# Router stage of a hybrid decoder layer: tile 0's router work between the pieces of the output product, token norm on ScalarE, first gather into two banks

## The chip, the cores and the metric

The kernel runs on one core of one Trainium2 chip. The metric is the device time of one execution in microseconds (us); of several executions the median counts. The engines are TensorE (PE in the profile; PEld is its weight load), VectorE (DVE), ScalarE (ACT), GpSimd (POOL) and SyncE (SP), which issues most of the DMAs. They run their own instruction streams and wait for each other through semaphores.

## What is computed

One decoder layer for 256 tokens of 1024 channels in float32: three token mixers (windowed attention, an RWKV-7 recurrence, cross-attention into 256 memory tokens), a gated sum of the three (`merged`), an output product, and a feed-forward part of 32 experts of which each token uses four. The change touches only the passage from the output product to the first expert:

```python
x = x + merged @ w_out                      # the output product
h = x * rsqrt(mean(x * x) + eps) * norm_ffn # the token norm
logits = h @ router_w + router_b            # 32 logits per token
top_val, top_idx = top_k(logits, 4)
gate = softmax(top_val)
# expert e, for the tokens that chose it:
u = h[tok] @ w1[e] + b1[e]                  # w1[e]: 1024 x 2048
act = clamped_swiglu(u)
y[tok] += gate * (act @ w2[e] + b2[e])      # w2[e]: 1024 x 1024
x = x + y
```

## The kernel before

**Tiling.** The 256 tokens are two tiles of 128 (index `t`), the 1024 channels eight blocks of 128 (`kc`) or two halves of 512 columns (`half`). All eight PSUM banks serve in turn until the experts begin: `claim` takes the next bank and waits until the one used eight claims earlier has been emptied, `done` says that it is filled, `filled` and `drained` wait for one or the other.

**Order.** Each engine's program is written out stage by stage from a list (`ORDER`), whose last stage is `wo`, the output product. What follows (the rest of the router stage) is written by hand on each engine. Nothing is reordered by a scheduler: an engine that waits holds up all that stands behind it in its own stream.

**The router stage on TensorE.** The output product is four products (`t`, `half`) of eight matmuls each (L753). After product (1, 0) come eight transposes of tile 0's `x` (`turn_x`, L441), after product (1, 1) tile 0's logits (`logits`, L772), then four transposes of the expert bias b1 (L790), tile 1's transposes and tile 1's logits, and three small matmuls (L796 to L799) that count, for each token and expert, how many earlier tokens chose the same expert: the rank. Then two gathers (L812) multiply the normalized tokens `xn` by a one-hot matrix `G`, which puts the tokens of the first two experts into columns: one gather for channels 0 to 511, the other for 512 to 1023, both through the same bank `XG`, so that the second waits until the first has been emptied into `xgT`. Two transposes of the gate weights (L885) follow, and the first expert's matmuls (L849).

**The router stage on VectorE.** It adds each finished product to `x` (L1206), empties the transposes with the norm's gain (`turned_x`, L976), picks the four best experts of a tile in a chain of eleven small instructions (`choose`, L1220 to L1232), writes the normalized tokens `xn` of both tiles (L1266, four instructions, times 1/rms and times the gain of each channel), copies b1 (L1270), chooses for tile 1, computes ranks (L1275, L1277) and the one-hot matrix (L1252), the gate weights (L1282 to L1290), and empties the gathers (L1297).

**ScalarE and GpSimd** compute 1/rms of each tile: a sum of squares (L1412) and two small instructions on GpSimd (L1649, L1651). ScalarE then computes the exponentials for the gate weights (L1598).

**The expert weights.** SyncE loads them in pieces of 2 MB, six to an expert (four of w1, two of w2), through eight slots. The first six pieces are issued when the slots' earlier contents are done with, pieces 3 and 6 only when the last output product (1, 1) is complete, since their slots hold `w_out`. Piece 8 goes to slot 0 and waits until the first expert's first quarter (16 matmul passes on slot 0) is done, and so on around the slots (`load_piece`, L1772).

Of the kernel before, what the change touches and what calls it, by code (L numbers as in the profile page):

```python
# [37 lines left out]
ACT = mybir.ActivationFunctionType  # L38
AX = mybir.AxisListType.X

P = 128
# [116 lines left out]
def build(nc, A, out):  # L158
    ctx = ExitStack()
    with ctx:  # L160
# [47 lines left out]
        flagi = sb("flagi", [P, 1], I32)  # L208
        small = sb("small", [P, NT, 8])
# [189 lines left out]
        ffn_gain = EA[:, 7, :]  # L399
# [8 lines left out]
        def _(pe):  # L408
# [336 lines left out]
            def wo(_):  # L745
                pe.wait_ge(S("merged_ready"), (NG - 1) * KC)
                for t in range(NT):
                    for half in range(2):
                        pe.wait_ge(S(f"wo_landed{half}"), 16)
                        w = wo_slots[half]  # L750
                        bank = claim("wo", t, half)
                        for kc in range(KC):
                            ins = mm(bank[:, :], merged[:, kc, t * P:(t + 1) * P], w[:, kc * W:(kc + 1) * W],  # L753
                                     start=(kc == 0), stop=(kc == KC - 1))
                        done(ins, "wo")

                        if t:
                            (turn_x, logits)[half](t - 1)

            def turn_x(t):  # L760

                for half in range(2):
                    drained(pe, "wo", t, half)
                turn_tile("nT", x, t)

            def logits(t):
                for half in range(2):
                    drained(pe, "nT", t, half)
                pe.wait_ge(S("late_landed"), 16 * 6)
                bank = claim("rl", t)  # L770
                for kc in range(KC):
                    ins = mm(bank[:, 0:E], hnT[:, kc, t * P:(t + 1) * P], rw[:, kc, :], start=(kc == 0), stop=(kc == KC - 1))  # L772
                done(ins, "rl")
# [11 lines left out]
            bank = claim("b1")  # L785
            turned_b1 = b1raw.rearrange("r (q p j) -> r q j p", j=RUN2, p=P)
            for q in range(4 // RUN2):
                for i in range(RUN2):
                    c = q * RUN2 + i
                    ins = nc.tensor.transpose(bank[:, c * P:(c + 1) * P], turned_b1[:, q, i, :], ident)  # L790
            done(ins, "b1")
            turn_x(NT - 1)
            logits(NT - 1)
            pe.wait_ge(S("sel_ready"), NT)
            bank = claim("rk", 0)
            done(mm(bank[:, 0:E], cc("earlier"), sel[:, 0, :], start=True, stop=True), "rk")  # L796
            bank = claim("rk", 1)
            mm(bank[:, 0:E], cc("ones"), sel[:, 0, :], start=True, stop=False)
            done(mm(bank[:, 0:E], cc("earlier"), sel[:, 1, :], start=False, stop=True), "rk")  # L799

# [3 lines left out]
            def gather(r, g, e):  # L804
                
                half = e % 2
                reached(pe, "xg_evac", r * HALVES + GROUP * g + e + 2)
                if half == 0:
                    pe.wait_ge(S("G_ready"), r * PAIRS_E + 2 * g + e // 2 + 2)
                for kc in range(4 * half, 4 * half + 4):  # L810
                    for t in range(NT):
                        ins = mm(XG[:, kc % 4 * 2 * CAP:(kc % 4 + 1) * 2 * CAP], xn[:, t, kc * P:(kc + 1) * P], G[:, t, :],  # L812
                                 start=(t == 0), stop=(t == NT - 1))
# [20 lines left out]
            def expert(r, g, j):  # L834
# [42 lines left out]
            def serve(r):  # L877
                pe.wait_ge(S("xg_evac"), r * HALVES)
                for half in range(2):
                    gather(r, 0, half - 2)  # L880
                if isinstance(r, int):

                    pe.wait_ge(S("gate_ready"), NT)
                    for t in range(NT):
                        ins = nc.tensor.transpose(GB[:, t * P:(t + 1) * P], Gw[:, t, :], ident)  # L885
                    ins.then_inc(S("gate_turned"), 1)
# [17 lines left out]
        def _(dve):  # L904
# [296 lines left out]
            def wo(_):  # L1201
                for t in range(NT):
                    for half in range(2):
                        ps = filled(dve, "wo", t, half)
                        s = slice(half * W, (half + 1) * W)
                        drain(tt(x[:, t, s], x[:, t, s], ps[:, :], ALU.add), "wo")  # L1206
                        if t:
                            (turned_x, choose)[half](t - 1)

            def turned_x(t):  # L1210
                turned_tile("nT", "norm_ffn", hnT, t)
# [38 lines left out]
            def one_hot(e):  # L1250
                for t in range(NT):
                    ins = tt(G[:, t, :].rearrange("p (e c) -> p e c", c=CAP), rep(cc("iota"), 2),  # L1252
                             each(rank[:, t, bass.ds(e, 2)], CAP), ALU.is_equal)
                ins.then_inc(S("G_ready"), 1)


            turned_x(NT - 1)
            for t in range(NT):
                dve.wait_ge(S("rstd_ready"), NORMS.index(("ffn", t)) + 1)
                drained(dve, "wo", t, 1)  # L1260
                dve.wait_ge(S("late_landed"), 16 * 6)

                for j in range(RUN1):
                    def by_run(row):
                        return row.rearrange("q (k p j) -> q k j p", j=RUN1, p=P)[:, :, j, :]
                    ins = stt(xn[:, t, :].rearrange("q (k j p) -> q k j p", j=RUN1, p=P)[:, :, j, :], by_run(x[:, t, :]),  # L1266
                              rst[:, 4 + t:5 + t], by_run(ffn_gain), ALU.mult, ALU.mult)
                ins.then_inc(S("xn_ready"), 1)
            ps = filled(dve, "b1")
            drain(v.tensor_copy(b1T.rearrange("p (q r j) -> p q j r", j=RUN2, r=P),  # L1270
                                ps[:, :].rearrange("p (q j r) -> p q j r", j=RUN2, r=P)), "b1")
            choose(NT - 1)
            for t in range(NT):
                ps = filled(dve, "rk", t)
                drain(stt(rank[:, t, 0:E], ps[:, 0:E], UNSEL, sel[:, t, :], ALU.add, ALU.mult), "rk")  # L1275
                drained(dve, "rk", t)
                link(ts(rank[:, t, 0:E], rank[:, t, 0:E], -UNSEL, None, ALU.add))  # L1277
            one_hot(0)
            for t in range(NT):

                dve.wait_ge(S("lexp_ready"), t + 1)
                link(tt(gate[:, t, 0:E], eqs[:, t, :], sel[:, t, :], ALU.mult))  # L1282
                link(v.tensor_reduce(flag[:, t:t + 1], gate[:, t, 0:E], AX, ALU.add))
                link(v.reciprocal(flag[:, t:t + 1], flag[:, t:t + 1]))
                link(ts(gate[:, t, 0:E], gate[:, t, 0:E], flag[:, t:t + 1], None, ALU.mult))
                v.tensor_copy(Gw[:, t, :].rearrange("p (h c) -> p h c", h=2)[:, :, 0:E], rep(gate[:, t, 0:E], 2)).then_inc(S("gate_ready"), 1)
# [612 lines left out]
```

## Time and profile before

| | |
|---|---|
| time, median of 3 runs | 1441.06 us (1439.89 to 1444.09) |
| the profiled execution, its own time | 1442.26 us |
| its span in the profile | 1440.5 us |
| PE busy | 1305.8 us, 91% |
| DVE busy | 501.0 us, 35% |
| ACT busy | 286.9 us, 20% |
| chain that ended last | PE 56%, DMA 30%, DVE 10% |
| expert weights loaded | 192 pieces of 2 MB |

The span has two parts. Up to about 461 us the mixers run and TensorE is the engine that is busy; from there to the end come the output product, the router stage and the 32 experts, in which the DMA engines carry about 428 GB/s almost without a pause. The chain that ended last follows TensorE and VectorE through the router stage and the first experts, and the expert weights from 733 us on. PE's share is an average over both parts and does not say what holds either of them.

### The profile page before, as it was taken

How to read it: one execution, taken by the hardware profiler on the slowest of the kernel's cores; microseconds unless marked ns; L12 is line 12 of the kernel's file. 1: busy time of each engine (PE TensorE's matmuls, PEld its weight loads, DVE VectorE, ACT ScalarE, POOL GpSimd, SP SyncE). 2: the span in 40 equal slices, each digit the busy share in tenths (PEclk: the TensorE clock that was granted, in tenths of full speed). 3: DMA queues.
4: the chain of work that ended last, by engine and by line, in shares of the span. 5: the costliest groups of instructions: out<-in, count | busy, mean ns of one | idle time of the engine just before them, and what ended most of it. 6: DMA issues, size and time to landing. Idle time of an engine off the chain costs nothing.

```text
span 1440.5 us, 20242 instructions
## 1 busy us (share of the span) xinstructions
PE 1305.8 (91%) x8265; PEld 714.1 (50%) x8265; DVE 501.0 (35%) x899; ACT 286.9 (20%) x585; POOL 70.3 (5%) x115
## 2 busy tenths in 40 slices
PE   5999998989899899999999889889998989888996
PEld 5847887877798443433433333333333333333332
DVE  4575445555753332322322232123221231213212
ACT  4534335433431110100100110001000110001000
POOL 0011123212000000000000000000000000000000
PEclk9999999999999999999999999999999999999998
DMA  9323333313157969999999999999999999999994
GB/s 288 118 81 125 118 119 117 118 60 118 60 175 269 403 277 429 427 427 428 427 429 428 427 429 428 429 428 429 429 427 429 429 429 429 429 429 427 428 429 196
DMA packets 69380, 465.26 MB, mean 323 GB/s; under 512 B 5678, under 2 KB 25864, under 8 KB 44616
## 3 DMA queue, kind: packets, MB, share of 16 engines
q1 hardware_dynamic: 67796, 462.48, 78.6%
q10 hardware_dynamic: 1524, 1.93, 0.5%
q8 instruction: 43, 0.70, 0.2%
q14 instruction: 17, 0.14, 0.0%
HBM read 463.35 MB, written 1.05 MB: 322 GB/s over the span
## 4 chain that ended last, share of the span: by engine, by line
PE 56%; DMA 30%; DVE 10%; issue 2%; ACT 1%; POOL 1%; DVEq 0%; ACTq 0%; SPq 0%; POOLq 0%
DMA ring<-in_exp_w 29%; PE bank L849 16%; PE bank L872 10%; PE bank L553 4%; PE bank L741 3%; PE bank L451 3%; PE bank L452 3%; PE bank L453 3%; PE bank L466 2%; PE bank L468 2%; PE bank L467 2%; PE bank L753 2%; DVE EA L1328 2%; PE bank L824 2%; DVE x L1303 1%
## 5 line engine op out<-in xcount | busy, mean ns | idle before, releaser
L849 PE MATMUL bank<-ring,merged 128*64 128x512 f32 x1536 | 341.5, 594 | 31.6 <-DMA ring<-in_exp_w 31.0
L1303 DVE TENSOR_TENSOR x<-x,bank 128x512 f32<-128x512 f32 x132 | 84.5, 681 | 679.6 <-PE bank L824 679.6
L849 PEld LDWEIGHTS bank<-ring,merged 128*64 128x64 f32 x1536 | 107.9, 137 | 260.2 <-issue 194.4
L872 PE MATMUL bank<-ring,EA 128*64 128x512 f32 x768 | 170.1, 595 | 24.0 <-DVE EA L1342 24.0
L1390 ACT ACTIVATE A<-bank 128x512 f32<-128x512 f32 x90 | 52.4, 598 | 478.0 <-PE bank L849 455.3
L924 DVE TENSOR_TENSOR w_lo<-ring,w_hi 128x1024 fp32r<-128x1024 f32 x78 | 97.0, 1252 | 93.0 <-ACT w_hi L1390 92.8
L872 PEld LDWEIGHTS bank<-ring,EA 128*64 128x64 f32 x768 | 53.5, 137 | 139.3 <-issue 108.5
L1390 ACT ACTIVATE w_hi<-ring 128x1024 fp32r<-128x1024 f32 x78 | 81.9, 1056 | 109.0 <-PE bank L468 67.9
L451 PE MATMUL bank<-h_hi,w_hi 128*128 128x256 f32 x304 | 91.5, 301 | 4.4 <-DVE w_lo L924 4.4
L1390 ACT ACTIVATE EA<-bank 128x512 f32<-128x512 f32 (+1 forms) x75 | 36.6, 492 | 290.5 <-PE bank L872 245.0
L452 PE MATMUL bank<-h_lo,w_hi 128*128 128x256 f32 x304 | 87.1, 287 | 0.0
L453 PE MATMUL bank<-h_hi,w_lo 128*128 128x256 f32 x304 | 87.1, 286 | 0.0
L824 PE MATMUL bank<-EA 64*128 64x512 f32 x264 | 74.5, 641 | 2.1 <-DVE x L1303 1.4
L812 PE MATMUL bank<-EA,xn 128*128 128x128 f32 x544 | 67.9, 279 | 2.0 <-DVE EA L1252 1.2
L812 PEld LDWEIGHTS bank<-EA,xn 128*128 128x128 f32 x544 | 64.9, 196 | 2.3 <-issue 1.3
L849 PE MATMUL bank<-PY,merged 128*64 128x512 f32 x256 | 58.0, 595 | 7.5 <-DMA PY<-in_exp_w 7.5
L466 PE MATMUL bank<-w_hi,h_hi 128*128 128x512 f32 x160 | 63.7, 398 | 0.0
L467 PE MATMUL bank<-w_lo,h_hi 128*128 128x512 f32 x160 | 62.4, 390 | 0.0
L468 PE MATMUL bank<-w_hi,h_lo 128*128 128x512 f32 x160 | 62.3, 390 | 0.0
L451 PEld LDWEIGHTS bank<-h_hi,w_hi 128*128 128x128 f32 x304 | 59.6, 196 | 5.5 <-issue 4.8
L849 PE MATMUL bank<-A,merged 128*64 128x512 f32 x256 | 58.0, 594 | 4.5 <-DMA A<-in_exp_w 4.5
L452 PEld LDWEIGHTS bank<-h_lo,w_hi 128*128 128x128 f32 x304 | 59.6, 196 | 0.5
(253 smaller groups left out, 1359.4 us busy)
## 6 DMA issues: line engine op xcount, KB each, us to landing
ring<-in_exp_w SPq DMA_DIRECT2D x144, 2048.0 KB, 31.8
PY<-in_exp_w SPq DMA_DIRECT2D x24, 2048.0 KB, 32.3
A<-in_exp_w SPq DMA_DIRECT2D x24, 2048.0 KB, 30.8
ring<-in_w_in SPq DMA_DIRECT2D x39, 1024.0 KB, 5.2
ring<-in_w_branch SPq DMA_DIRECT2D x6, 1024.0 KB, 5.4
ring<-in_w_mem_kv SPq DMA_DIRECT2D x4, 1024.0 KB, 5.2
A<-in_w_out SPq DMA_DIRECT2D x1, 2048.0 KB, 8.0
ring<-in_w_out SPq DMA_DIRECT2D x1, 2048.0 KB, 8.5
```

The lines of the kernel that those rows point to most:

```text
L451: mm(bank[:, 0:T], hi[:, kc, :], h_hi[:, kc, :], start=(kc == 0), stop=False)
L452: mm(bank[:, 0:T], hi[:, kc, :], h_lo[:, kc, :], start=False, stop=False)
L453: ins = mm(bank[:, 0:T], lo[:, kc, :], h_hi[:, kc, :], start=False, stop=(kc == KC - 1))
L466: mm(bank[:, :], h_hi[:, kc, ts_], hi[:, k, :], start=(kc == 0), stop=False)
L467: mm(bank[:, :], h_hi[:, kc, ts_], lo[:, k, :], start=False, stop=False)
L812: ins = mm(XG[:, kc % 4 * 2 * CAP:(kc % 4 + 1) * 2 * CAP], xn[:, t, kc * P:(kc + 1) * P], G[:, t, :], start=(t == 0), stop=(t == NT - 1))
L824: mm((C0, C1)[half][:, :], GTw[s, t * P:(t + 1) * P], ysb[s, :], start=True, stop=True).then_inc(S("c_filled"), 1)
L849: ins = mm(bank[hs, :], xgT[:, j // 2, kc, j % 2 * CAP:(j % 2 + 1) * CAP], w[:, row * 2 * D + c * W:row * 2 * D + (c + 1) * W], start=(kc ...
L872: ins = mm(YB[hs, :], actT[:, (2 * c + s) * CAP:(2 * c + s + 1) * CAP], w[:, c * D + half * W:c * D + (half + 1) * W], start=(s + c == 0), ...
L924: tt(part_quarter(w_lo, q), raw_quarter(dve, q), part_quarter(w_hi, q).bitcast(F32), ALU.subtract).then_inc(S("w_lo_ready"), 1)
L1303: tt(x[:, t, s], x[:, t, s], (C0, C1)[half][:, :], ALU.add).then_inc(S("c_added"), 1)
L1390: return a.activation(o, i, ACT.Copy)
```

## The change

Four things are done together.

1. **Order of the router stage.** Each product of the output product can now be made in two pieces. Tile 0's transposes come after product (0, 1) and after product (1, 0), the transposes of b1 after those; product (1, 1) is cut in half, and between its halves stand tile 0's logits and the first half of tile 1's transposes. Tile 1's logits come in two groups of four. The rank matmuls of tile 0 are no longer behind tile 1's choice.
2. **Token norm.** `xn` is written by ScalarE (a copy times 1/rms, two instructions per tile, each behind the tile's sum of squares) and no longer holds the gain. The gain is applied when a gather is emptied: `gathered` multiplies by `ffn_gain`, eight values per partition, instead of copying. Its load changes from a broadcast of 4 KB rows (512 KB) to 512 runs of two floats (4 KB).
3. **First gather.** The second half goes into bank `TU`, so it does not wait for the first to be emptied. The expert waits for the first half of `xgT` ahead of its first quarter of matmuls and for the second half ahead of its third.
4. **Gate weights.** They are computed on VectorE after the first two gathers are emptied (`weigh`), and transposed on TensorE between the second and the third quarter of the first expert.

TensorE, from product (1, 0) to the first gather, before. L753 is the output product, L441 transposes `x`, L772 the logits, L790 the transposes of b1, L796 to L799 the ranks, L812 the gather:

```order
L753 MATMUL bank<-A,merged 128x512 x7
...
L441 MATMUL bank<-const,x 128x128 [waits gz_drained]
L441 MATMUL bank<-const,x 128x128 x3
L753 MATMUL bank<-ring,merged 128x512 [waits pj_drained,wo_landed1]
L753 MATMUL bank<-ring,merged 128x512 x7
L772 MATMUL bank<-EA,A 128x32 [waits late_landed,gz_drained,hT_drained]
...
L790 MATMUL bank<-const,EA 128x128 [waits pj_drained]
...
L441 MATMUL bank<-const,x 128x128 [waits wo_drained]
...
L772 MATMUL bank<-EA,A 128x32 [waits late_landed,wo_drained,hT_drained]
...
L796 MATMUL bank<-EA,const 128x32 [waits hT_drained,sel_ready]
```

And now. L751 is the output product, L783 transposes `x`, L793 b1, L800 the logits, L767 to L778 the ranks, L827 the gather:

```order
L793 MATMUL bank<-const,EA 128x128 [waits pj_drained,late_landed]
...
L751 MATMUL bank<-ring,merged 128x512 x3
L800 MATMUL bank<-EA,A 128x32 [waits hT_drained,pj_drained]
L800 MATMUL bank<-EA,A 128x32 x7
L783 MATMUL bank<-const,x 128x128 [waits wo_drained]
L783 MATMUL bank<-const,x 128x128 x3
L751 MATMUL bank<-ring,merged 128x512 [waits wo_landed1]
L751 MATMUL bank<-ring,merged 128x512 x3
L767 MATMUL bank<-EA,const 128x32 [waits wo_drained,sel_ready]
...
L778 MATMUL bank<-EA,const 128x32 [waits sel_ready]
L827 MATMUL bank<-EA,xn 128x128 [waits rk_drained,hT_drained,rl_drained,xn_ready,G_ready,wo_drained,b1_drained]
```

Tile 0's logits, b1 and half of tile 1's transposes have moved ahead of the end of product (1, 1); behind it stand the other half, tile 1's logits and the ranks, and the gather now waits for `xn_ready`.

VectorE, from the add of product (1, 1) to the first one-hot matrix, before. L1206 adds a product, L1220 to L1232 are `choose`, L976 empties transposes, L1266 writes `xn`, L1270 copies b1, L1275 and L1277 are the ranks, L1252 the one-hot matrix:

```order
L1206 TENSOR_TENSOR x<-x,bank 128x512 [waits wo_filled]
L1220 SCALAR_TENSOR_TENSOR EA<-bank,rst,EA 128x32 [waits rstd_ready,rl_filled,zero_ready,late_landed]
...
L976 TENSOR_TENSOR A<-bank,vecT 128x4x128 [waits hT_filled] x2
L1266 SCALAR_TENSOR_TENSOR xn<-x,rst,EA 128x4x128 [waits late_landed,wo_drained,rstd_ready]
...
L1270 COPY EA<-bank 128x4x128 [waits b1_filled]
L1220 SCALAR_TENSOR_TENSOR EA<-bank,rst,EA 128x32 [waits rstd_ready,rl_filled,zero_ready,late_landed]
...
L1275 SCALAR_TENSOR_TENSOR EA<-bank,EA 128x32 [waits rk_filled]
...
L1252 TENSOR_TENSOR EA<-const,EA 128x128 [waits dve_step]
```

And now (L1222 adds, L1255 empties transposes, L1242 to L1250 are ranks and one-hot matrix of one tile, L1265 begins `choose`):

```order
L1255 TENSOR_TENSOR A<-bank,vecT 128x4x128 [waits hT_filled]
L1222 TENSOR_TENSOR x<-x,bank 128x512 [waits wo_filled]
L1255 TENSOR_TENSOR A<-bank,vecT 128x4x128 [waits hT_filled]
L1242 SCALAR_TENSOR_TENSOR EA<-bank,EA 128x32 [waits rk_filled]
L1244 TENSOR_SCALAR EA<-EA 128x32 [waits rk_drained]
L1250 TENSOR_TENSOR EA<-const,EA 128x128 [waits dve_step]
L1265 SCALAR_TENSOR_TENSOR EA<-bank,rst,EA 128x32 [waits rstd_ready,rl_filled,zero_ready,late_landed]
...
L1242 SCALAR_TENSOR_TENSOR EA<-bank,EA 128x32 [waits rk_filled]
```

Between the add of product (1, 1) and tile 1's choice there is one instruction that empties transposes and three of tile 0's ranks; tile 0's choice, the other half, b1 and `xn` are gone from there.

The diff, cut to what the orders above do not show:

```diff
@@ TensorE
             def gather(r, g, e):
                 half = e % 2
-                reached(pe, "xg_evac", r * HALVES + GROUP * g + e + 2)
+                bank = TU if e == -1 else XG
+                if e != -1:
+                    reached(pe, "xg_evac", r * HALVES + GROUP * g + e + 2)
...
@@ TensorE, expert(r, g, j)
-                pe.wait_ge(S("xg_evac"), r * HALVES + GROUP * g + j // 2 * 2 + 2)
                 reached(pe, "act_ready", k)
                 for s in range(4):
+                    if s % 2 == 0:
+                        pe.wait_ge(S("xg_evac"), r * HALVES + GROUP * g + j // 2 * 2 + 1 + s // 2)
+                    if isinstance(k, int) and k == 0 and s == 2:
+                        pe.wait_ge(S("gate_ready"), NT)
+                        for t in range(NT):
+                            ins = nc.tensor.transpose(GB[:, t * P:(t + 1) * P], Gw[:, t, :], ident)
+                        ins.then_inc(S("gate_turned"), 1)
...
@@ TensorE, serve(r)
+                if isinstance(r, int):
+                    pe.wait_ge(S("xn_ready"), NT)
                 for half in range(2):
                     gather(r, 0, half - 2)
-                if isinstance(r, int):
-
-                    pe.wait_ge(S("gate_ready"), NT)
...
@@ VectorE, gathered(r, g, e)
-                v.tensor_copy(dst, src).then_inc(S("xg_evac"), 1)
+                tt(dst, src, each(ffn_gain[:, 4 * half:4 * half + 4], 2 * CAP), ALU.mult).then_inc(S("xg_evac"), 1)
@@ VectorE, serve(r)
                 if isinstance(r, int):
+                    weigh()
                     dve.wait_ge(S("gate_turned"), 1)
@@ ScalarE
                 squares(("ffn", t), 4 + t, 1, lambda j: x[:, t, :], lambda j: EA[:, 4 + t, :])
+                act.wait_ge(S("rstd_ready"), NORMS.index(("ffn", t)) + 1)
+                for j in range(RUN1):
...
+                    ins = a.activation(xn[:, t, :].rearrange("q (k j p) -> q k j p", j=RUN1, p=P)[:, :, j, :], by_run(x[:, t, :]),
+                                       ACT.Copy, scale=rst[:, 4 + t:5 + t])
+                ins.then_inc(S("xn_ready"), 1)
@@ SyncE
-            sp.dma_start(ffn_gain, A["norm_ffn"].to_broadcast([P, D])).then_inc(S("late_landed"), 16)
+            sp.dma_start(ffn_gain.rearrange("p (k j) -> p k j", j=RUN1), A["norm_ffn"].rearrange("o (k p j) -> p (o k) j", p=P, j=RUN1),
+                         allow_slow_non_contiguous=True).then_inc(S("late_landed"), 16)
```

## Rows read from the trace of the kernel before

**Rows 1.** Windows: us, busy PE, PEld, DVE, ACT, POOL, PEclk, DMA share, GB/s.

```profile
539.00:1410.00 871.00, 798.32 (x3946) 308.24 (x3942) 217.01 (x420) 84.17 (x150) 0.00 (x0) 1.00 1.01 428
...
535.00:539.00 4.00, 4.00 (x21) 1.30 (x19) 0.00 (x0) 0.60 (x1) 0.00 (x0) 1.00 1.01 385
```

**Rows 2.** Timeline of SyncE's DMA issues, start and length in us.

```profile
455.20 4.10 SPq L1816 DMA_DIRECT2D EA<-in_router_b  x1
461.02 2.33 SPq L1772 DMA_DIRECT2D ring<-in_exp_w  x5
...
490.56 0.33 SPq L1772 DMA_DIRECT2D ring<-in_exp_w  x1
...
514.95 23.72 SPq L1772 DMA_DIRECT2D ring<-in_exp_w  x6
```

**Rows 3.** Windows of half a microsecond in the router stage, columns as in rows 1.

```profile
493.50:494.00 0.50, 0.15 (x2) 0.00 (x0) 0.43 (x4) 0.29 (x1) 0.00 (x0) 1.00 1.01 393
...
497.00:497.50 0.50, 0.50 (x5) 0.50 (x4) 0.50 (x2) 0.00 (x0) 0.00 (x0) 0.50 0.92 360
...
504.50:505.00 0.50, 0.50 (x4) 0.50 (x4) 0.43 (x4) 0.00 (x0) 0.00 (x0) 0.50 0.00 0
...
507.00:507.50 0.50, 0.50 (x5) 0.45 (x3) 0.09 (x1) 0.00 (x0) 0.00 (x0) 0.78 0.00 0
...
515.50:516.00 0.50, 0.50 (x4) 0.14 (x2) 0.00 (x0) 0.00 (x0) 0.00 (x0) 1.00 1.31 262
```

**Rows 4.** The chain that ended last, 482 to 526 us: start, length, what.

```profile
482.79 0.87 PE bank L441 x8
...
490.53 1.72 PE bank L772 x16
...
492.38 0.26 DVE EA L1220
...
495.13 0.68 DVE A L976
495.81 2.65 DVE xn L1266 x4
...
499.26 0.24 DVE EA L1220
...
501.46 0.64 PE bank L796 x2
...
502.53 0.44 PE bank L799 x2
...
503.07 0.20 DVE EA L1275
...
503.51 0.50 DVE EA L1252 x2
...
504.15 3.50 PE bank L812 x16
...
511.26 13.95 PE bank L849 x64
```

**Rows 5.** Timeline of VectorE: start, length, instruction, idle time before it.

```profile
490.56 0.69 DVE L1206 TENSOR_TENSOR x<-x,bank 128x512 f32<-128x512 f32 x1 [5.86 <-PE bank L753]
...
505.98 0.22 DVE L1287 TENSOR_REDUCE flag<-EA 128x1 f32<-128x68 f32 x1
```

**Rows 6.** Timelines of ScalarE and GpSimd.

```profile
491.34 1.06 ACT L1412 ACTIVATE EA<-x 128x1024 f32<-128x1024 f32 x1 [13.46 <-DVE x L1206]
...
492.85 0.55 POOL L1651 TENSOR_TENSOR rst<-ssq,negh 128x1 f32<-128x1 f32 x1
```

**Rows 7.** Timeline of TensorE, a gather inside the first expert.

```profile
527.13 1.95 PE L812 MATMUL bank<-EA,xn 128*128 128x128 f32 x16
```

**Rows 8.** DMA: a queue (packets, MB, share of 16 engines); an issue, us to landing.

```profile
q10 hardware_dynamic: 1524, 1.93, 0.5%
...
EA<-in_norm_ffn SPq DMA_DIRECT2D x1, 512.0 KB, 8.9
```

More of the change, by code:

```diff
@@ L208, in build @@
         flagi = sb("flagi", [P, 1], I32)
+        ffn_gain = sb("ffn_gain", [P, KC])
         small = sb("small", [P, NT, 8])
@@ L398, in build @@
         usb = A1[:, 0, :]
-        ffn_gain = EA[:, 7, :]
         hnT = A1[:, 0:2, :].rearrange("p a (b t) -> p (a b) t", t=T)
@@ L746, in wo @@
                 pe.wait_ge(S("merged_ready"), (NG - 1) * KC)
[L747 to L758, printed above, removed]
@@ L760, in turn_x, with product @@
-            def turn_x(t):
-                for half in range(2):
[L763 to L768, printed above, removed]
-                pe.wait_ge(S("late_landed"), 16 * 6)
-                bank = claim("rl", t)
-                for kc in range(KC):
+                def product(t, half, kcs, bank):
+                    pe.wait_ge(S(f"wo_landed{half}"), 16)
+                    for kc in kcs:
+                        ins = mm(bank[:, :], merged[:, kc, t * P:(t + 1) * P], wo_slots[half][:, kc * W:(kc + 1) * W],
+                                 start=(kc == 0), stop=(kc == KC - 1))
+                    return ins
@@ new lines, in wo @@
+                for half in range(2):
+                    done(product(0, half, range(KC), claim("wo", 0, half)), "wo")
+                turn_x(0, 0)
+                done(product(1, 0, range(KC), claim("wo", 1, 0)), "wo")
+                turn_x(0, 1)
+                turn_b1()
+                last = claim("wo", 1, 1)
+                product(1, 1, range(KC // 2), last)
+                logits(0, range(KC), claim("rl", 0))
+                turn_x(1, 0)
+                done(product(1, 1, range(KC // 2, KC), last), "wo")
@@ new lines, in wo @@
+                pe.wait_ge(S("sel_ready"), 1)
+                done(mm(claim("rk", 0)[:, 0:E], cc("earlier"), sel[:, 0, :], start=True, stop=True), "rk")
+                later = claim("rk", 1)
+                mm(later[:, 0:E], cc("ones"), sel[:, 0, :], start=True, stop=False)
+                turn_x(1, 1)
+                bank = claim("rl", 1)
+                logits(1, range(KC // 2), bank)
+                logits(1, range(KC // 2, KC), bank)
+                pe.wait_ge(S("sel_ready"), NT)
+                done(mm(later[:, 0:E], cc("earlier"), sel[:, 1, :], start=False, stop=True), "rk")
@@ L782, in _ @@
                     stages[st](arg)
[L785 to L799, printed above, removed]
             for kind, idx in in_bank[-8:]:
@@ L1251, in one_hot @@
                 for t in range(NT):
-                    ins = tt(G[:, t, :].rearrange("p (e c) -> p e c", c=CAP), rep(cc("iota"), 2),
-                             each(rank[:, t, bass.ds(e, 2)], CAP), ALU.is_equal)
+                    ins = hot(e, t)
                 ins.then_inc(S("G_ready"), 1)
[L1257 to L1286, printed above, removed]
```

92 lines of the change are left out of this document (72 added, 20 removed).

## The prediction

> **What bounds the kernel now.** I read the windows first. From 539 us to 1410 us the DMA engines carry 428 GB/s at a share of 1.01, while PE is busy for 798 of 871 us [rows 1]: in the expert part the stream of weights sets the end, and PE has 73 us to spare. So only what moves this stream counts. SyncE's issues say when it runs: the first six pieces go out from 461.02, pieces 3 and 6 at 490.56, when product (1, 1) is done, and then nothing until 514.95 [rows 2]. The half-microsecond windows show that the stream is empty in between: 0 GB/s in 504.5 to 505.0, data again in 515.5 to 516.0 [rows 3]. Piece 8 waits for the first quarter of the first expert, so the question is when that quarter ends. It is 514.95 now; every microsecond by which it comes earlier is one off the end, as long as the first eight pieces have landed by then. The chain of waits shows what lies ahead of it: product (1, 1) ends at 490.53, the first expert starts at 511.26 [rows 4], 20.73 us in which PE waits for VectorE much of the time. The first quarter then takes 514.95 - 511.26 = 3.69 us.
>
> **The change part by part.** I write the new path from 490.53 to the end of that quarter.
>
> Added ahead of the end of product (1, 1): four transposes of b1, tile 0's logits, four transposes of tile 1. Eight transposes take 0.87, tile 0's logits 1.72 [rows 4], so 0.44 + 1.72 + 0.44 = 2.60. PE does not wait among them: product (1, 0)'s add and both of tile 0's empties end while the first half of product (1, 1) runs (3.4 us, half of the 6.87 between 483.66 and 490.53; 483.66 is the end of the transposes, 482.79 + 0.87). Product (1, 1) ends at 493.13, and pieces 3 and 6 are issued 2.6 us later.
>
> Behind it, each with its hand-over. The add of product (1, 1): 0.69 [rows 5] and 0.03, to 493.85. Half of tile 1's transposes: 0.44 and 0.06, to 494.35. Emptying them: 0.68 [rows 4] and 0.07, to 495.10. The last four logits matmuls, half of 1.72: to 495.96. The choice for tile 1: 499.26 to 501.46 is 2.20, and 0.13 for PE's hand-over (492.38 less the logits' end at 492.25), to 498.29. One rank matmul: 502.53 to 503.07 is 0.54, at the low clock; I keep that, to 498.83. Rank and one-hot matrix: 503.07 to 504.15 is 1.08, less one of the two one-hots, 0.25, so 0.83, to 499.66. The gather may start there.
>
> What left this path: tile 0's choice, half of the empties, the four `xn` instructions (2.65), b1's copy, tile 0's ranks, and the emptying between the gathers. Their cover: tile 0's choice runs on VectorE beside the second half of product (1, 1); b1's copy beside its first half; tile 0's ranks beside tile 1's logits. If `xn` were late the gain would go. Before, 1/rms of tile 1 was there at 492.85 + 0.55 = 493.40, 2.15 us after the add ended at 491.25 [rows 5, 6]; now that is 493.85 + 2.15 = 496.0. The trace has no `xn` on ScalarE. Its pass over 1024 columns takes 1.06 [rows 6]; VectorE's two instructions per tile take 1.33. Between once and twice the latter `xn` is ready from 497.1 to 498.7; I take 1.06, the same engine and width. Both ends lie ahead of 499.66, by 2.6 and by 1.0 us, so it costs nothing, and no gain comes of it either.
>
> The two gathers are 32 passes. This is the term that I know least. At the high clock 16 passes take 1.95 [rows 7], at the low one 3.50 [rows 4]: 3.9 or 7.0. The granted clock says why: PE falls quiet within 493.5 to 494.0, after 493.65, and from 497.0, 3.3 us later, the clock is 0.50, the 1.2 GHz level; it is back at 2.4 GHz within 507.0 to 507.5, some 3.1 us after the gather began at 504.15 [rows 3, 4]. I carry these two distances over. In the new order PE falls quiet at about 495.96 and has only one rank matmul until 499.66, so the clock should drop near 499.3 and return near 502.8. Then 3.1 us go at 0.219 per pass (14 passes), and 18 at 0.122 (2.2): 5.3 us, to 504.96. The Trainium skill ("TensorE: Matmul & The Clock Gate", Part 1) says that the point at which the clock comes back moves from one run of the same kernel to the next. By that the gather would cost anything between the two ends in one execution or another, 1433.4 to 1436.7 for the median, where the row gives one number; the one execution traced here can't show it.
>
> The first quarter starts 0.04 later and takes 3.69: to 508.69, against 514.95: 6.26 earlier. At the high clock throughout it is 0.2 for the rank matmul and 1.4 for the gather better, 507.1; at the low clock 1.7 worse, 510.4.
>
> Given back: the gate weights' transposes now stand between the first expert's quarters, two at 0.11, so 0.2. They count because piece 12 waits for the end of the first expert's fifth piece, and there the stream runs thin already: 385 against 428 GB/s in 535 to 539 [rows 1]. Their wait for `gate_ready` costs nothing: from the one-hots' end at 504.01 to the row at 505.98 the weights take 1.97 [rows 4, 5]; after the second gather is emptied (504.96 + 0.9) they are ready at 507.8, and PE comes to them after two quarters of 13.95 / 4 [rows 4], at 504.96 + 7.0 = 512.0. The emptying with the gain replaces a copy of 512 columns by a product of 512 columns: L976 does the same in 0.68, beside TensorE's work on the down-projection in every later expert, where it is off the path. The added wait in each expert falls into PE's spare 73 us. If that cover were gone, it would have to cost over 2 us per expert to show.
>
> The earlier end of the quarter is only worth something after the first fill. The stream is empty by 504.5 now; with pieces 3 and 6 issued 2.6 us later, by 507.1 at the latest. That is ahead of 508.69, so the fill does not bind; it caps the gain at about 8 us.
>
> Sum: 6.26 - 0.2 = 6.06, so 6.0. The profiled execution took 1442.26 (span 1440.5 and 1.8 around it) and would take 1436.2. It lies 1.2 above the median, so the median goes from 1441.06 to 1435.0.
>
> **The rivals.**
> 1. The low clock holds through both gathers: 6.06 - 1.7 = 4.36, the median at 1436.7. For it: the pause ahead of the gather is as long as the one after which the clock fell. Against it: the two gathers are now one stretch without a pause.
> 2. The clock never drops: 6.06 + 1.6 = 7.7, 1433.4. For it: PE works longer before its pause. Against: a pause of this kind dropped it before.
> 3. `xn` takes over the wait. It decides from 3.66 us per tile on (499.66 - 496.0), and each microsecond beyond costs one; at 9.7 us the gain is gone and the median stays at 1441. Against it: 1.06 for the same width. I also put here that the path is freed and something that the trace does not show takes its place.
> 4. Slower: the gain's load in runs of 8 bytes. It stands on SyncE's queue ahead of all expert weights, and b1's transposes now wait for it within the output product. The queue q10 took 0.5% of 16 times 1440.5 us for 1524 packets, 76 ns each [rows 8]; 512 runs over 16 engines are 2.4 us, against 1.2 us for the 512 KB that go away. The router bias's issue ended at 459.3 and the weights waited until 461.02 [rows 2], so 1.2 us more is hidden. The load was issued before 455.20 and took 8.9 [rows 2, 8], so it landed by 464.1, and b1 is due at 483.7: 19.6 us. It decides when a run costs 0.6 us: 32 per engine then take 19.6 us. At 1 us each they take 32, the output product waits 12.4, and 6.0 of gain leave 1447.4. The Trainium skill ("DMA: Bandwidth & Descriptors", Rules for kernel authors) warns of such a load: a strided last dimension becomes one descriptor per element, to be avoided. By that rule there are 1024 of them, and the deciding price halves to 0.3 us, still four times the row's 76 ns; no row of before shows such a load.
>
> **How the numbers follow.** The forecast, 1435.0, has 0.55, the low clock 0.17, the high clock 0.14, the third rival 0.09, the slower one 0.05. The range takes in both clock ends, 1433.4 and 1436.7, and about 1.2 us on either side, by which the profiled execution and the median differ: 1432.2 to 1438.0. That leaves out the last two rivals. A measurement of this kernel can tell about 0.3%, 4.3 us, from no change. Faster by more are the forecast, the high clock and half of rival 1: 0.77. Within 0.3%: the other half and the third rival, 0.18. Slower: 0.05.
>
> **What would show it.** In the profile after, SyncE's first issue behind pieces 3 and 6 comes some 47.7 us after the first piece's, where it was 514.95 - 461.02 = 53.9; product (1, 1) ends 2.6 us later against the start of the output product; the gather follows one-hot's end without a wait for `xn`; the granted clock is 0.5 in part of the gather; the stream of weights is as dense behind it, and its end moves by the same 6 us. I am wrong if the first issue moves by 6 and the end does not, if PE waits for `late_landed` or `xn_ready`, or if VectorE comes late to tile 1's transposes because tile 0's choice is still running.

## The result, and the profile after

| | before | changed |
|---|---|---|
| time, median of 11 runs each | 1442.85 us (1439.89 to 1444.19) | 1438.78 us (1436.51 to 1440.69) |
| ratio, with its 95% interval | 1 | 0.9967 (0.9958 to 0.9976) |
| the profiled execution, its own time | 1442.26 us | 1438.81 us |
| its span in the profile | 1440.5 us | 1436.9 us |
| first issue behind the fill, counted from the fill's first issue | 514.95 - 461.02 = 53.93 us | 510.39 - 461.87 = 48.52 us |

The change makes the kernel faster by 0.33%: 4.8 us by the ratio (3.5 to 6.1), 4.1 us by the two medians. The time is 3.8 us above the forecast of 1435.0 and 0.8 us outside its range.

The answers to [rows 2], SyncE's DMA issues in the changed kernel (start, length in us, line, what):

```profile
455.21 0.43 SPq L1844 DMA_DIRECT2D ffn_gain<-in_norm_ffn  x1
...
456.26 3.86 SPq L1847 DMA_DIRECT2D EA<-in_router_b  x1
461.87 2.35 SPq L1802 DMA_DIRECT2D ring<-in_exp_w  x5
...
494.06 0.33 SPq L1802 DMA_DIRECT2D ring<-in_exp_w  x1
...
510.39 24.24 SPq L1802 DMA_DIRECT2D ring<-in_exp_w  x6
```

Everything starts 0.85 us later here (461.87 against 461.02); the issue of `w_out`, ahead of every load that the change touches, is already 0.98 us later (453.25 against 452.27). Counted from there, the last pieces of the fill go out 2.65 us later than before, and the first issue behind the fill 5.41 us earlier. The last row matters as much as its start: the six issues of this row now spread over 24.24 us, where they took 23.72 [rows 2].

The answers to [rows 4], the chain that ended last, in order of time:

```profile
494.07 0.70 DVE x L1222
...
494.81 0.66 PE bank L783 x4
495.47 0.81 PE bank L800 x8
496.29 0.06 issue
496.35 1.06 PE bank L800 x8
...
497.54 0.26 DVE EA L1265
...
499.76 0.65 PE bank L775 x2
500.44 0.20 DVE EA L1242
...
500.88 0.30 DVE EA L1250
...
501.32 5.45 PE bank L827 x32
506.77 7.02 PE bank L870 x32
513.78 0.37 PE bank L862 x2
514.15 7.02 PE bank L870 x32
```

From the add of product (1, 1) at 494.07 to the first expert at 506.77 the chain now takes 12.70 us; before, from 490.56 [rows 5] to 511.26 [rows 4], it took 20.70. Against that stand the 2.67 us by which product (1, 1) ends later (494.05 - 461.87 against 490.53 - 461.02). Neither b1's copy nor `xn` stands in the chain any more. The two transposes of the gate weights (L862) do: they part the first expert's first half from its second.

The answers to [rows 3], half-microsecond windows with the columns of [rows 1]:

```profile
497.50:498.00 0.50, 0.00 (x0) 0.00 (x0) 0.42 (x2) 0.50 (x2) 0.00 (x0) 0.94 1.07 459
498.00:498.50 0.50, 0.00 (x0) 0.00 (x0) 0.43 (x4) 0.48 (x2) 0.00 (x0) 0.50 0.92 393
...
504.50:505.00 0.50, 0.50 (x5) 0.50 (x5) 0.00 (x0) 0.00 (x0) 0.00 (x0) 0.74 0.92 393
...
506.50:507.00 0.50, 0.50 (x5) 0.27 (x5) 0.19 (x1) 0.00 (x0) 0.00 (x0) 1.00 0.00 0
...
511.00:511.50 0.50, 0.50 (x6) 0.17 (x4) 0.00 (x0) 0.00 (x0) 0.00 (x0) 1.00 1.64 328
```

Two things can be read. The granted clock falls to 0.50, the 1.2 GHz level, within 0.6 us after TensorE went quiet at 497.41, and comes back within 504.5 to 505.0; by the mean of 0.74 in that window about 3.4 us after the gather began. And the stream is empty from 506.5 to 511.0; before it was empty by 504.5 and until 515.5 [rows 3]. It also stands nearly still from 493.0 to 495.0 now (33 GB/s and less), where before it ran on: pieces 3 and 6 are issued later. That pause lies within the fill and does not hold up the first issue, as the fill is in by 506.5.

The answers to [rows 1], the two windows behind the restart:

```profile
531.00:535.00 4.00, 4.00 (x22) 1.34 (x20) 0.00 (x0) 0.60 (x1) 0.00 (x0) 1.00 0.87 307
535.00:1406.00 871.00, 798.28 (x3946) 311.68 (x3942) 216.88 (x420) 84.16 (x150) 0.00 (x0) 1.00 1.01 428
```

The long stretch is as before, 428 GB/s for 871 us. The thin spot ahead of it has grown: 307 GB/s instead of 385. In time of a full stream that is (428 - 307) / 428 x 4 = 1.13 us lost, against 0.40 before: 0.73 us of the gain are given back here.

### The profile page after: what moved, and what is told of

It is laid out like the page before. It is cut to its first block, busy times and chain, and to the rows that moved or that the text cites. A ratio compares the mean times of both kernels' runs of the same rounds, so it can differ in the third digit from the quotient of the medians.

```text
span 1436.9 us, 20266 instructions
## 1 busy us (share of the span) xinstructions
PE 1306.0 (91%) x8265; PEld 716.8 (50%) x8265; DVE 499.0 (35%) x895; ACT 289.3 (20%) x589; POOL 70.5 (5%) x115
## 3 DMA queue, kind: packets, MB, share of 16 engines
q10 hardware_dynamic: 1524, 1.93, 0.4%
## 4 chain that ended last, share of the span: by engine, by line
PE 56%; DMA 30%; DVE 9%; issue 2%; ACT 1%; POOL 1%; DVEq 0%; ACTq 0%; SPq 0%; POOLq 0%
DMA ring<-in_exp_w 29%; PE bank L870 16%; PE bank L893 10%; PE bank L553 4%; PE bank L741 3%; PE bank L451 3%; PE bank L452 3%; PE bank L453 3%; PE bank L466 2%; PE bank L468 2%; PE bank L467 2%; PE bank L751 2%; DVE EA L1350 2%; PE bank L839 2%; DVE x L1325 1%
## 5 line engine op out<-in xcount | busy, mean ns | idle before, releaser
L827 PE MATMUL bank<-EA,xn 128*128 128x128 f32 x544 | 67.8, 279 | 0.9 <-DVE EA L1250 0.9
L827 PEld LDWEIGHTS bank<-EA,xn 128*128 128x128 f32 x544 | 65.0, 196 | 1.0 <-issue 1.0
```

Of the source, the lines that this page charges most:

```text
L827: ins = mm(bank[:, kc % 4 * 2 * CAP:(kc % 4 + 1) * 2 * CAP], xn[:, t, kc * P:(kc + 1) * P], G[:, t, :], start=(t == 0), stop=(t == NT - 1))
```

## The experiments

The prediction rests on two claims: that nothing but the restart of the weight stream sets the end, and that the restart's time is the sum of the steps ahead of it. The first three runs test the first claim, the next four take the sum apart, and the last two try an order beyond the change. All edits are made to the changed kernel. "First issue" is the issue behind the fill, counted from the fill's first one, in the one profiled execution of each kernel; "spread" is the length of the row that begins with it. Each kernel was timed beside the kernel before, whose median was 1442.95, 1442.79 and 1443.23 us over 25, 22 and 9 runs.

| kernel | median, us | runs | ratio to before (95%) | first issue, us | spread, us |
|---|---|---|---|---|---|
| before | 1442.85 | 11 | 1 | 53.93 | 23.72 |
| changed | 1438.78 | 11 | 0.9967 (0.9958 to 0.9976) | 48.52 | 24.24 |
| delay_first | 1445.08 | 10 | 1.0019 (1.0007 to 1.0031) | 55.34 | 24.24 |
| delay_fifth | 1445.76 | 10 | 1.0021 (1.0011 to 1.0030) | 48.50 | 31.30 |
| delay_fourth_expert | 1437.98 | 9 | 0.9965 (0.9955 to 0.9975) | 48.53 | 24.23 |
| warm | 1437.23 | 5 | 0.9961 (0.9947 to 0.9975) | 46.66 | 24.24 |
| norm_on_vector | 1439.94 | 7 | 0.9973 (0.9962 to 0.9985) | 49.02 | 24.24 |
| one_bank | 1439.42 | 10 | 0.9978 (0.9967 to 0.9989) | 49.54 | 24.24 |
| old_order | 1442.13 | 10 | 0.9992 (0.9980 to 1.0003) | 51.63 | 24.24 |
| early_gather | 1434.22 | 4 | 0.9936 (0.9919 to 0.9953) | 45.59 | 24.24 |
| early_split | 1436.74 | 6 | 0.9962 (0.9949 to 0.9974) | 46.92 | 24.24 |

### Which release does the end hang on?

The same 6.9 us of extra work for TensorE, eight matmuls on a bank that is free, is put in three places: ahead of the first quarter of the first expert, behind its fourth quarter, and behind the fourth quarter of the fourth expert.

```diff
@@ delay_first: TensorE, expert(r, g, j)
+            def idle_work(n, bank):
+                for _ in range(n):
+                    mm(bank[:, :], ident, x[:, 0, 0:W], start=True, stop=True)
...
+                if isinstance(k, int) and k == 0:
+                    idle_work(8, U0)
                 for s in range(4):
@@ delay_fifth instead, behind the four quarters (k == 3 in delay_fourth_expert)
                     piece_used(ins, j, s)
+                if isinstance(k, int) and k == 0:
+                    idle_work(8, YB)
                 scatter(n, 0)
```

In the kernel with the delay in the fourth expert, TensorE also waits for the bank to be emptied first.

> Eight extra matmuls of 128x512 (0.86 us each in the output product, 6.9 us together) ahead of the first expert's first quarter, into a bank that the quarter then overwrites. Both theories (the end of the weights' stream follows the releases of piece 8 and of piece 12; or that of piece 8 alone): the first issue behind the fill comes 6.9 us later, and so does the end, about 1438.8 + 6.9 = 1445.7 us. If the stream has slack behind its restart, the end moves by less.

> The same eight matmuls behind the first expert's fourth quarter: pieces 8 to 11 are released as in the changed kernel, piece 12 some 6.9 us later. Theory of two releases: the stream runs dry around 531 us, already thin there in the changed kernel (307 GB/s over 4 us), and the end moves by 6 to 6.9 us, to about 1445. Rival, only the first release counts: no change, 1438.8.

> The same eight matmuls behind the fourth expert's fourth quarter. By the issue times of the changed kernel's trace and 4.9 us per piece the stream lags the releases there by some 7.6 us. Theory of two releases: the delay is hidden, 0 to 0.5 us. Rival, that PE's own time counts in every expert: plus 6.9.

Measured against the changed kernel: +6.3 us, +7.0 us, -0.8 us. SyncE's issues of delay_first, then of delay_fifth:

```profile
459.10 2.52 SPq L1809 DMA_DIRECT2D ring<-in_exp_w  x5
...
514.44 24.24 SPq L1809 DMA_DIRECT2D ring<-in_exp_w  x6
```

```profile
461.50 2.48 SPq L1809 DMA_DIRECT2D ring<-in_exp_w  x5
...
510.00 31.30 SPq L1809 DMA_DIRECT2D ring<-in_exp_w  x6
```

In delay_first the first issue comes 6.8 us later and everything follows. In delay_fifth the first issue does not move at all (48.50), and the time grows just as much: the row is 7.06 us longer. SyncE's fifth issue of the row by itself, before, in the changed kernel and in delay_fifth:

```profile
534.91 0.33 SPq L1772 DMA_DIRECT2D ring<-in_exp_w  x1
```

```profile
530.87 0.33 SPq L1802 DMA_DIRECT2D ring<-in_exp_w  x1
```

```profile
537.54 0.33 SPq L1809 DMA_DIRECT2D ring<-in_exp_w  x1
```

Counted from the row's first issue it comes after 19.96, 20.48 and 27.54 us. This is piece 12, the one that the prediction names. A window of delay_fifth, and one of delay_fourth_expert:

```profile
532.00:538.00 6.00, 5.14 (x24) 1.65 (x26) 4.03 (x8) 0.38 (x1) 0.00 (x0) 1.00 0.00 0
```

```profile
600.00:640.00 40.00, 39.14 (x188) 16.98 (x184) 10.86 (x22) 4.63 (x8) 0.00 (x0) 1.00 1.01 429
```

For 6 us the stream of delay_fifth stands at 0 GB/s, nearly as long as the delay. In the fourth expert the stream runs at 429 GB/s through the same delay, and the time does not grow (the -0.8 us lie inside the intervals).

So the end hangs on two releases, not on one. The arithmetic behind it is short: the row's first four pieces are 4 x 2048 KB, which at 428 GB/s take 19.6 us, and the fifth goes out 20.48 us after the first, when the stream has just run dry; before it went out after 19.96. (The row's length, 24.24, holds one more issue and is longer by a constant.) Each microsecond that this distance grows is lost like a microsecond of the first issue. By the fourth expert a reserve has gathered, and there TensorE's spare time hides 6.9 us.

### What the low clock costs

Two matmuls of 512 columns, 1.7 us at the 0.86 each of the output product (in the trace they are busy for 1.96), go into the pause in which TensorE waits for tile 1's choice.

```diff
@@ TensorE, ahead of the last rank matmul
                 logits(1, range(KC // 2, KC), bank)
+                for _ in range(2):
+                    mm(TU[:, :], ident, x[:, 0, 0:W], start=True, stop=True)
                 pe.wait_ge(S("sel_ready"), NT)
```

> Two extra matmuls of 128x512 (1.7 us) behind tile 1's logits, in the pause of 2.35 us in which PE waits for tile 1's choice, into a bank that is free then. If that holds the clock at its high level through the gathers, these take 3.9 us instead of 5.45 and the rank matmul 0.2 less: the first issue 1.5 to 1.8 us earlier, the end as much, about 1437.2. If the clock falls nevertheless: no change.

The gather in TensorE's timeline of this kernel (start, length, line, what, count, idle time before it), and the windows of the pause and of the gather:

```profile
500.38 3.81 PE L829 MATMUL bank<-EA,xn 128*128 128x128 f32 x32 [0.92 <-DVE EA L1252]
```

```profile
497.00:500.00 3.00, 1.89 (x6) 0.68 (x4) 2.25 (x14) 2.48 (x5) 0.00 (x0) 1.00 1.02 434
500.00:504.00 4.00, 3.62 (x32) 3.65 (x32) 0.93 (x2) 0.00 (x0) 0.00 (x0) 1.00 1.00 426
```

The clock stays at 1.00, the gather takes 3.81 us instead of 5.45, the first issue comes 1.86 us earlier and the median is 1.55 us lower. The intervals of the two ratios overlap, so the time alone would not settle it; the rows do. The low clock costs this kernel about 1.9 us on the path, 1.64 of it in the gather.

### What each part of the change is worth

Three kernels each take one part back: the token norm on VectorE, both first gathers through the bank `XG`, the order of TensorE and VectorE as it was (with the norm on ScalarE, the two banks and the late gate weights kept).

```diff
@@ norm_on_vector: VectorE; xn's instructions are gone from ScalarE, normed(t) is two products x times 1/rms
                 ranks(0)
+                normed(0)
+                normed(1)
                 choose(1)
@@ one_bank: TensorE, gather(r, g, e)
-                bank = TU if e == -1 else XG
-                if e != -1:
-                    reached(pe, "xg_evac", r * HALVES + GROUP * g + e + 2)
+                bank = XG
+                reached(pe, "xg_evac", r * HALVES + GROUP * g + e + 2)
@@ old_order: TensorE (VectorE alike)
-                last = claim("wo", 1, 1)
-                product(1, 1, range(KC // 2), last)
+                done(product(1, 1, range(KC), claim("wo", 1, 1)), "wo")
                 logits(0, range(KC), claim("rl", 0))
+                turn_b1()
                 turn_x(1, 0)
-                done(product(1, 1, range(KC // 2, KC), last), "wo")
-                pe.wait_ge(S("sel_ready"), 1)
+                turn_x(1, 1)
+                logits(1, range(KC), claim("rl", 1))
+                pe.wait_ge(S("sel_ready"), NT)
```

> The changed kernel with the token norm undone: VectorE writes xn (times 1/rms, the gain still applied when a gather is emptied) between tile 0's ranks and tile 1's choice. VectorE is idle there for 0.70 us; four instructions take 2.1 to 2.65 us. Theory: they lie on the path to the first release, first issue 1.5 to 2 us later, about 1440.5. Rival, that the norm was hidden anyway: no change, 1438.8.

> The changed kernel with both first gathers through one bank again. The second waits for the emptying of the first, about 0.75 us. Theory: first issue 0.7 us later, the end hardly to be told apart, 1439.5. Rival, that the pause also costs clock: up to 2 us.

> The changed kernel with the old order of products, transposes, logits, choices and ranks on TensorE and VectorE; norm on ScalarE, two banks and late gate weights stay. The old path to the gather without the four xn instructions: 1.0 to 1.5 us longer than the new one. Theory: first issue 1 to 1.5 us later, about 1440. Rival, that the order is the main part of the gain: 3 us or more, 1442.

The first issue comes 0.50, 1.02 and 3.11 us later than in the changed kernel. Only the last is resolved in the time as well: old_order is 3.35 us above the changed kernel and can't be told from the kernel before. Rows of the three, in this order; first VectorE's `xn` in norm_on_vector, then TensorE's gathers in one_bank, then the end of the router stage on TensorE in old_order:

```profile
496.60 1.67 DVE L1248 TENSOR_SCALAR xn<-x,rst 128x512 f32<-128x512 f32 x4
```

```profile
499.16 3.62 PE L826 MATMUL bank<-EA,xn 128*128 128x128 f32 x16 [0.92 <-DVE EA L1249]
503.56 2.05 PE L826 MATMUL bank<-EA,xn 128*128 128x128 f32 x16 [0.78 <-DVE merged L1318]
```

```profile
496.77 2.19 PE L796 MATMUL bank<-EA,A 128*128 128x32 f32 x16 [2.31 <-DVE A L1251]
501.34 0.63 PE L767 MATMUL bank<-EA,const 128*128 128x32 f32 x2 [2.37 <-DVE EA L1272]
...
503.74 6.10 PE L823 MATMUL bank<-EA,xn 128*128 128x128 f32 x32 [0.92 <-DVE EA L1246]
```

- **Norm on VectorE.** I expected 1.5 to 2 us, as `xn` cost 2.65 before [rows 4]. Without the gain in it the four instructions take 1.67, part of that in time in which VectorE was idle anyway, and the gather is 0.3 us shorter (5.15). It comes to 0.50. The expectation missed mainly because the part's old price belonged to another instruction, a product with the gain; the shorter gather was not foreseen either.
- **One bank.** The pause of 0.78 between the gathers is back, and the two take 3.62 + 2.05 = 5.67 instead of 5.45. Expected 0.7 us, found 1.02.
- **Old order.** Expected 1 to 1.5 us, found 3.11. TensorE waits 2.31 us for the emptied transposes and runs all 16 logits passes behind them; tile 1's choice ends 1.62 us later, counted from the fill's first issue, although product (1, 1) ends 2.67 us earlier. Three rank matmuls and two one-hot matrices are 0.84 more, and the gather is 0.65 us longer (6.10). The order is the main part of the change, as the rival expectation had it.

The three parts make 4.6 of the 5.4 us. The rest, with the gate weights' move, was not tried alone.

### A version beyond the change

Tile 0's half of the first gathers needs nothing of tile 1's choice. It can fill the pause ahead of the last rank matmul.

```diff
@@ early_gather: TensorE, ahead of the last rank matmul
                 logits(1, range(KC // 2, KC), bank)
+                pe.wait_ge(S("G0_ready"), 1)
+                pe.wait_ge(S("xn_ready"), 1)
+                for half in range(2):
+                    gather_tile(0, half)
                 pe.wait_ge(S("sel_ready"), NT)
                 done(mm(later[:, 0:E], cc("earlier"), sel[:, 1, :], start=False, stop=True), "rk")
@@ and at the place of the gathers
-                for half in range(2):
-                    gather(r, 0, half - 2)
+                    pe.wait_ge(S("G_ready"), 1)
+                    for half in range(2):
+                        gather_tile(1, half).then_inc(S("xg_filled"), 1)
@@ early_split: the second half of tile 0 stands behind the rank matmul
+                gather_tile(0, 0)
                 pe.wait_ge(S("sel_ready"), NT)
                 done(mm(later[:, 0:E], cc("earlier"), sel[:, 1, :], start=False, stop=True), "rk")
+                gather_tile(0, 1)
```

`G0_ready` is a new semaphore, raised behind tile 0's one-hot matrix.

> The changed kernel with the first gathers split by token tile: tile 0's half (16 of 32 passes) runs in the pause in which PE waits for tile 1's choice, tile 1's half behind the one-hot matrix. Theory: 16 passes leave the path and the other 16 run at the high clock, 1.95 us instead of 5.45: both releases 3 to 3.5 us earlier, about 1435.5. If the clock falls in the second pause: 1.9 us, 1436.9. If the first fill (landed 4 to 5 us ahead of the first issue in the changed kernel) should bind, less.

> The early gather once more, with tile 0's half parted around the last rank matmul: 8 passes (channels 0 to 511) ahead of it, 8 behind it in the second pause of 0.92 us. In the early gather the 16 passes ran partly at the low clock and held the rank matmul back by 0.7 us. Theory: the first issue comes 0.5 to 0.9 us earlier than there (45.6 us behind the fill's first issue), the time about 1433.6, which the rounds can hardly tell from 1434.2. Limit: the fill, which landed about 44.2 us behind its first issue there; an earlier first issue than 44 would bring nothing.

TensorE's timeline in early_gather:

```profile
495.89 3.39 PE L783 MATMUL bank<-EA,xn 128*128 128x128 f32 x16
499.08 0.47 PE L779 MATMUL bank<-EA,const 128*128 128x32 f32 x2
500.47 2.02 PE L783 MATMUL bank<-EA,xn 128*128 128x128 f32 x16 [0.92 <-DVE EA L1263]
```

Tile 0's 16 passes run mostly at the low clock, 3.39 us, and overrun the pause: the rank matmul comes 0.7 us late. But the 16 passes that are left on the path take 2.02. The first issue comes 2.93 us earlier than in the changed kernel, where 3 to 3.5 was expected, and the median falls by 4.6 us, to 1434.22. It beats both kernels; of the 4.6, 2.9 are shown in the rows, the rest is scatter or not found.

Early_split was meant to mend the 0.7. TensorE's timeline and two windows of it:

```profile
496.59 1.70 PE L783 MATMUL bank<-EA,xn 128*128 128x128 f32 x8
499.13 0.64 PE L778 MATMUL bank<-EA,const 128*128 128x32 f32 x2 [0.84 <-DVE EA L1289]
499.57 4.94 PE L783 MATMUL bank<-EA,xn 128*128 128x128 f32 x24
```

```profile
497.00:497.50 0.50, 0.50 (x5) 0.50 (x4) 0.43 (x3) 0.50 (x2) 0.00 (x0) 0.50 0.92 393
...
503.50:504.00 0.50, 0.50 (x5) 0.50 (x4) 0.50 (x1) 0.00 (x0) 0.00 (x0) 0.68 1.07 459
```

I expected 0.5 to 0.9 us less than early_gather; it came out 1.3 us later in the first issue. The rank matmul is on time, but now the clock is low from 497.0 until 503.5, and the 24 passes behind it take 4.94 us. In early_gather the clock was back by 500.0, ahead of tile 1's half. The step that failed is the clock's return, which I had taken to come as early as there.

## Why the prediction missed

The time lies 3.8 us above the forecast. Of that 1.8 is the base: 1441.06 is the median of three runs, 1442.85 that of eleven. The other 2.0 is the gain: 6.06 against the 4.07 between the medians. The steps that failed are the margin that stood for the scatter of the base and, in the gain, the sizes of two terms: tile 1's transposes and logits, 0.55 us too small, and what is given back at piece 12, 0.2 for 0.73.

**The base.** The step "about 1.2 us on either side" of the range failed. It took one difference, between the profiled execution and a median of three, for the scatter. The three runs themselves spread over 4.2 us, and the median of more runs of the kernel before came out between 1442.8 and 1443.2. A margin of 2.1 us around the two clock ends would have held the time.

**The path up to the first issue.** Its mechanism held but for the clock's fall, and its size was too large: 5.41 instead of 6.26 earlier, 48.52 us behind the fill's first issue instead of 47.7. Term by term:

- Product (1, 1) later by 2.67: forecast 2.60.
- The stretch from there to tile 1's choice failed in its size. The four transposes took 0.66 instead of 0.44, and behind them the logits are one stretch of 0.81 + 0.06 + 1.06 on TensorE, 1.94 with hand-overs, where I had 0.75 for emptying and 0.86 for the last four. I counted the emptying as the limit; TensorE, with the first four logits still to do, ran as long. Together 0.55 too little.
- The choice 2.35 (2.33), the rank matmul and its hand-over 0.68 (0.54), rank and one-hot 0.88 (0.83), the first quarter 3.62 (3.69 and 0.04).
- The gather 5.45 against 5.3. The size is right, its model only in part. Carried over from [rows 3], the clock was to fall 3.3 us after TensorE fell quiet; it fell after 0.6 at most. The row was misread as a fall out of a pause: in 497.0 to 497.5 TensorE is busy all the time [rows 3]. The clock's return sets the 5.45, and it came about 3.4 us after the gather began, near the 3.1 carried over. That was in part luck: behind the same wait of 0.92 us it came about 2.8 us after the gather's start in norm_on_vector and 4.8 us in old_order, whose gathers took 5.15 and 6.10.
- `xn`: two instructions of a tile took 1.39, not 1.06. ScalarE's timeline:

```profile
496.96 1.39 ACT L1623 ACTIVATE xn<-x,rst 128x512 f32<-128x512 f32 x2 [0.96 <-POOL rst L1681]
```

It is ready at 498.36, 3 us ahead of the gather at 501.32, and between the two bounds once they are moved by 0.85 (498.0 and 499.6). TensorE never waits for it. (The lower bound was worked out with 1.06 and not with the 1.33 that the sentence names; that would have been 497.3.)

**Given back: 0.2, and it was 0.7.** The prediction named the place, piece 12 and the thin spot, and mis-sized the term. The transposes took 0.37 and not 0.22, two halves of the first expert 14.04 and not 13.95, and the distance from the first issue to piece 12 grew by 0.52. I costed the transposes alone; what counts is the distance of the later release from the first, which delay_fifth shows to be worth its full length. By the thin spot's windows 0.73 is lost, 0.2 more than the distance accounts for. By the stream, 5.41 - 0.73 = 4.68. Between the two profiled executions the last piece that is waited for came 4.04 us earlier, counted from the fill's first issue (1406.87 - 461.87 against 1410.06 - 461.02). So of the 2.0 by which the gain fell short, 0.85 lies on the path, 0.53 in what is given back, and the remaining 0.6 stays open: over 871 us, one GB/s of 428 would be 2 us.

**The rivals.** The first two bracket the gather well: warm is rival 2 made by hand, worth 1.9 us on the path where I had 1.6. Rival 3 is out, since `xn` is on time. Rival 4, the slower one, is out by these lines of the profile after:

```profile
DMA packets 69764, 464.73 MB, mean 323 GB/s; under 512 B 6190, under 2 KB 26376, under 8 KB 45000
```

```profile
ffn_gain<-in_norm_ffn SPq DMA_DIRECT2D x1, 4.0 KB, 7.9
```

The load landed 7.9 us after its issue, sooner than the broadcast did [rows 8]. The router bias's issue ended at 460.12, 1.75 us ahead of the fill's first, against 1.72 before. The price of 76 ns came from a queue that the load does not use: q10 has the same 1524 packets in both profiles.

**The two rules.** The load makes 512 packets: before, 5678 were under 512 bytes, now 6190. The Trainium skill ("DMA: Bandwidth & Descriptors", Rules for kernel authors) has one descriptor per element for a strided last dimension, and by it the prediction counted 1024. That was a misreading: the last dimension of this load is two floats side by side, so it is not strided, and the trace shows one packet per run. The prediction's other rule of the Trainium skill ("TensorE: Matmul & The Clock Gate", Part 1), that the point of the clock's return moves from run to run of one kernel, would, as the prediction put it, have spread the gather between 3.9 and 7.0 us. The changed kernel and the three kernels with a delay behind the gather or just ahead of the first quarter have the same router stage: their four gathers took 5.45, 5.40, 5.42 and 5.45 us. In these four executions the trace does not agree: with the same code ahead of it, the gather stands at one value.

## What to carry to other kernels

When a stream of loads through a ring of slots sets the end, look for every release at which the ring is about to run dry, not only the first: compare the spread of the releases with the time that the pieces between them take. Work moved off the path to the restart can land between two such releases and cost its full length there. And before a forecast of a few microseconds, ask what the base is worth: three runs that spread over 4 us fix a median to no better than about 2.

## What the runs showed of the hardware

**The clock in a short pause.** In the same pause behind tile 1's logits, two matmuls of 512 columns kept the granted clock at 1.00, while passes of the gather, which keep TensorE busy too, did not. Windows of early_gather:

```profile
496.00:496.50 0.50, 0.50 (x5) 0.50 (x5) 0.26 (x2) 0.50 (x2) 0.00 (x0) 0.80 1.00 426
496.50:497.00 0.50, 0.50 (x5) 0.50 (x4) 0.43 (x3) 0.50 (x1) 0.00 (x0) 0.50 1.21 492
...
500.00:500.50 0.50, 0.03 (x1) 0.06 (x1) 0.29 (x1) 0.00 (x0) 0.00 (x0) 1.00 1.00 426
```

The clock falls in the first window and is at the 1.2 GHz level in the second with TensorE busy all the time, straight from tile 1's logits; it is at 2.4 GHz in a window in which TensorE is nearly idle. So a pause is not what the fall needs: [rows 3] and early_split (497.0 to 497.5) show it under a busy TensorE as well. Why the fillers and the gather's passes differ was not settled.

**The scatter ahead of the change.** The code ahead of the weight fill is the same in all these kernels but for the gain's load, yet the fill's first issue lay anywhere from 459.10 to 461.87 in the profiled executions. Windows of the first 100 us, of delay_first and of old_order:

```profile
0.00:100.00 100.00, 81.25 (x458) 62.21 (x459) 63.02 (x99) 46.50 (x86) 10.52 (x17) 1.00 0.52 167
```

```profile
0.00:100.00 100.00, 81.28 (x458) 62.15 (x459) 63.04 (x99) 46.59 (x86) 10.50 (x17) 1.00 0.52 167
```

Three kernels have the granted clock at 1.00 there, the others 0.97 or 0.98. With 1.00 the fill began at 459.10 (delay_first) and 459.70 (one_bank), earlier than in all others, and their profiled executions took 1.7 and 2.1 us less than their medians. But with 1.00 it began at 461.83 too (old_order), whose profiled execution took no less than its median. So the clock of the first 100 us does not settle where the fill begins, and the cause of the scatter stays open.
